# Scaling of u and first sums of the inverse on GpSimd, VectorE's level sum ahead of columns and decays, A0 transposed in step 4

## The diff under test

The scaling of u (`u_part`) goes from VectorE to GpSimd, to the end of other steps, but for the first group of 512 tokens, which stays on VectorE (`first_u`). The first sum of the inverse's upper half (B0 plus identity) leaves VectorE; GpSimd computes both sums in a new `first_sums`, one step later than before, the one from B0 on all 128 partitions, before it writes the lower 64 from A0. On VectorE the second halves of `columns` and `decays` come behind `level`. Tiles with no output of their own are transposed in step 3 (the fourth) and not 2; `x_scale` on GpSimd comes one step earlier.

```diff
@@ -326,7 +326,7 @@
                 def stage(i):
                     return (i, 1) if i < 4 else ((i - 4) % 3, (i - 4) // 3 + 2)
 
-                UP = ((1, 3), (2, 0), (2, 2), (3, 0))
+                UP = ((1, 3), (2, 1), (2, 3), (3, 1))
                 WEIGHT = {16 * NSB + 2 + 2 * w: w for w in range(12)}
 
                 LO, HI = slice(0, 64), slice(64, 128)
@@ -336,6 +336,9 @@
 
                 def own(n):
                     return n >= TPRE
+
+                def flip_step(n):
+                    return 2 if own(n) else 3
 
                 def tile_of(n):
                     s, t = n // 4, n % 4
@@ -484,7 +487,7 @@
                             m.then_inc(s_pkv, 1)
                             e.wait_ge(s_E, n + 1)
                             heads(b6, lambda h: K[:, h, tsl], lambda h: K[:, h, tsl]).then_inc(s_pK, 1)
-                        elif st == 2:
+                        if st == flip_step(n):
                             e.wait_ge(s_A0, n + 1)
                             bt = b6[:].bitcast(BF16)
                             for h in range(4):
@@ -800,15 +803,9 @@
                             if m >= 2:
                                 e.wait_ge(s_pP, m - 1)
                             e.scalar_tensor_tensor(out=flat(A0t[m % 2][:, 4 * i:4 * i + 4, :]), in0=b6[:, 0:512], scalar=-1.0, in1=Em[:], op0=ALU.mult, op1=ALU.mult).then_inc(s_A0, 1)
-                        elif st == 2:
+                        elif st == flip_step(n):
                             e.wait_ge(s_pT, n + 1)
                             e.tensor_copy(out=flat(B0t[m % 2][:, 4 * i:4 * i + 4, :]), in_=b6[:].bitcast(BF16)[:, 0:512]).then_inc(s_B0, 1)
-                        elif st == 3:
-                            e.wait_ge(s_B0, n + 1)
-                            if m >= 2:
-                                e.wait_ge(s_pY21, m - 1)
-                                e.wait_ge(s_Y2, m - 1)
-                            e.tensor_tensor(out=XY[m % 2][HI, 4 * i:4 * i + 4, :], in0=B0t[m % 2][HI, 4 * i:4 * i + 4, HI], in1=ident_b4(HI), op=ALU.add).then_inc(s_XH, 1)
 
                     def pre_own(n):
                         o = n - TPRE
@@ -858,21 +855,15 @@
                             m = e.scalar_tensor_tensor(out=c_, in0=Odn[:, h, :], scalar=orc[:, h:h + 1], in1=c_, op0=ALU.mult, op1=ALU.mult)
                         m.then_inc(s_cat, 1)
 
-                    def u_part(s, i):
-                        v = 4 * s + i
-                        if v < 2:
-                            x_ = x_fm[v]
-                            e.wait_ge(s_xfm[v], 16)
+                    def first_u(i):
+                        if i < 2:
+                            x_ = x_fm[i]
+                            e.wait_ge(s_xfm[i], 16)
                         else:
-                            x_ = xTq[v % 2][:]
-                            e.wait_ge(s_xq[v % 2], 16 * (v // 2))
-                        e.wait_ge(s_b7, B7["rb", s] + 1)
-                        if s >= 2 and i == 0:
-                            e.wait_ge(s_pco, s - 1)
-                            e.wait_ge(s_pj, first_item(s - 1))
-                            if s - 2 >= SPRE - 1:
-                                e.wait_ge(s_us, 16 * (s - 2 - (SPRE - 1) + 1))
-                        e.tensor_tensor(out=uT[s % 2][:, 2 * i:2 * i + 2, :], in0=x_, in1=rbc[:].unsqueeze(1).to_broadcast([128, 2, 512]),
+                            x_ = xTq[i % 2][:]
+                            e.wait_ge(s_xq[i % 2], 16)
+                        e.wait_ge(s_b7, B7["rb", 0] + 1)
+                        e.tensor_tensor(out=uT[0][:, 2 * i:2 * i + 2, :], in0=x_, in1=rbc[:].unsqueeze(1).to_broadcast([128, 2, 512]),
                                         op=ALU.mult).then_inc(s_u, 1)
 
                     def columns(s):
@@ -888,6 +879,8 @@
                         e.tensor_tensor(out=zz[:, 0, :].rearrange("p (t h) -> p t h", t=4), in0=ab_[:, :, 0:4], in1=dtb4, op=ALU.add).then_inc(s_gz, 1)
                         e.tensor_scalar(out=zz[:, 1, :].rearrange("p (t h) -> p t h", t=4), in0=ab_[:, :, 4:8], scalar1=-1.0, scalar2=None, op0=ALU.mult).then_inc(s_gz, 1)
                         e.tensor_copy(out=cc[:, 32:w], in_=b7[:, 32:w]).then_inc(s_b7, 1)
+
+                    def columns_rest(s):
                         e.wait_ge(s_gz, 4 * s + 2)
                         e.scalar_tensor_tensor(out=nz[:], in0=zz[:], scalar=-1.0, in1=zz[:], op0=ALU.mult, op1=ALU.min).then_inc(s_gz, 1)
                         e.tensor_scalar(out=zp[:], in0=zz[:], scalar1=0.0, scalar2=None, op0=ALU.max).then_inc(s_gz, 1)
@@ -908,6 +901,11 @@
                         e.tensor_copy(out=dd[:].rearrange("p a n -> p (a n)"), in_=b7[:, 0:32])
                         e.wait_ge(s_P, s + 1)
                         e.tensor_tensor(out=r_[64:128, 0:w], in0=b7[64:128, 128:128 + w], in1=P[64:128, 0:w], op=ALU.subtract).then_inc(s_b7, 1)
+
+                    def decays_rest(s):
+                        w = 384 if s >= SPRE else 256
+                        P = Pr[s % 2][:].rearrange("p a n -> p (a n)")
+                        r_ = r1[:].rearrange("p a n -> p (a n)")
                         e.wait_ge(s_b7, B7["de", s] + 1)
                         e.tensor_copy(out=P[64:128, 0:w], in_=r_[64:128, 0:w]).then_inc(s_P3, 1)
                         e.wait_ge(s_P3, 2 * s + 1)
@@ -981,10 +979,14 @@
                                 columns(hs // 4)
                             if st == 2 and hs % 4 == 3 and 0 <= hs // 4 < NSB:
                                 decays(hs // 4)
-                            if 0 <= hs // 4 + 1 < NSB and (hs % 4, st) in UP:
-                                u_part(hs // 4 + 1, UP.index((hs % 4, st)))
+                            if hs // 4 == -1 and (hs % 4, st) in UP:
+                                first_u(UP.index((hs % 4, st)))
                             if 0 <= m < T // 2:
                                 level(m, lst)
+                            if st == 2 and hs % 4 == 2 and 0 <= hs // 4 < NSB:
+                                columns_rest(hs // 4)
+                            if st == 2 and hs % 4 == 3 and 0 <= hs // 4 < NSB:
+                                decays_rest(hs // 4)
                             if st == 3 and TPRE <= hs - 5 < T:
                                 pre_own(hs - 5)
 
@@ -997,12 +999,18 @@
                             e.wait_ge(s_sc, s + 1)
                             V = KV[n % 5][:, 4:8, :]
                             e.tensor_tensor(out=V, in0=V, in1=col4(sc[s % 3][:, 2, 4 * t:4 * t + 4]), op=ALU.mult).then_inc(s_vb, 1)
-                        elif st == 3:
-                            X = XY[m % 2][:, 4 * i:4 * i + 4, :]
-                            e.wait_ge(s_A0, n + 1)
-                            if m >= 2:
-                                e.wait_ge(s_pY21, m - 1)
-                            e.tensor_tensor(out=X[LO], in0=A0t[m % 2][LO, 4 * i:4 * i + 4, LO], in1=ident_b4(LO), op=ALU.add).then_inc(s_XL, 1)
+
+                    def first_sums(n):
+                        m, i = n // 2, n % 2
+                        X = XY[m % 2][:, 4 * i:4 * i + 4, :]
+                        e.wait_ge(s_B0, n + 1)
+                        if m >= 2:
+                            e.wait_ge(s_pY21, m - 1)
+                            e.wait_ge(s_Y2, m - 1)
+                        e.tensor_tensor(out=X, in0=B0t[m % 2][:, 4 * i:4 * i + 4, HI], in1=ident_bf[:, HI].unsqueeze(1).to_broadcast([128, 4, 64]), op=ALU.add).then_inc(s_XH, 1)
+                        e.wait_ge(s_A0, n + 1)
+                        e.wait_ge(s_XH, n + 1)
+                        e.tensor_tensor(out=X[LO], in0=A0t[m % 2][LO, 4 * i:4 * i + 4, LO], in1=ident_b4(LO), op=ALU.add).then_inc(s_XL, 1)
 
                     def scale_state(n):
                         s, t, tsl = tile_of(n)
@@ -1029,6 +1037,19 @@
                         e.tensor_tensor(out=xr[:], in0=xms[:], in1=mhalf[:, 0:4], op=ALU.pow).then_inc(s_xr, 1)
                         e.wait_ge(s_xr, s + 1)
                         e.tensor_tensor(out=diag[:], in0=ident4(), in1=col4(xr[:]), op=ALU.mult).then_inc(s_dg, 1)
+
+                    def u_part(s, i):
+                        v = 4 * s + i
+                        x_ = xTq[v % 2][:]
+                        e.wait_ge(s_xq[v % 2], 16 * (v // 2))
+                        e.wait_ge(s_b7, B7["rb", s] + 1)
+                        if s >= 2 and i == 0:
+                            e.wait_ge(s_pco, s - 1)
+                            e.wait_ge(s_pj, first_item(s - 1))
+                            if s - 2 >= SPRE - 1:
+                                e.wait_ge(s_us, 16 * (s - 2 - (SPRE - 1) + 1))
+                        e.tensor_tensor(out=uT[s % 2][:, 2 * i:2 * i + 2, :], in0=x_, in1=rbc[:].unsqueeze(1).to_broadcast([128, 2, 512]),
+                                        op=ALU.mult).then_inc(s_u, 1)
 
                     def softplus_b(s):
                         c0 = gs0(s)
@@ -1113,13 +1134,15 @@
```

(6 more changed lines are left out.)

## The program it belongs to

```python
u = rms_norm(h, mix_norm_gain[layer])
proj = u @ w_in[layer]
...
dqkv = causal_short_conv(dqkv, dn_conv_w[layer])        # 4 taps, silu
dq, dk, dv = jnp.split(dqkv, 3, axis=-1)
...
# gated_delta_rule, chunks of 64, 4 heads of 128
q = l2_norm(q) * (Dk ** -0.5)
k = l2_norm(k)
...
decay = jnp.cumsum(g, axis=-1)
l_mask = jnp.where(tril, jnp.exp(jnp.where(tril, diff, 0.0)), 0.0)
a_strict = jnp.where(strict, jnp.einsum('bhnid,bhnjd->bhnij', k_beta, k) * l_mask, 0.0)
t_mat = a_strict + jnp.eye(CHUNK, dtype=f32)
value = lax.linalg.triangular_solve(t_mat, v_beta, left_side=True, lower=True,
                                    unit_diagonal=True)
k_cumdecay = lax.linalg.triangular_solve(t_mat, k_beta * jnp.exp(decay)[..., None],
                                         left_side=True, lower=True, unit_diagonal=True)
...
def step(S, inp):
    qd, kc, val, att, kt, cd = inp
    v_new = val - jnp.einsum('bhcd,bhde->bhce', kc, S)
    o = jnp.einsum('bhcd,bhde->bhce', qd, S) + jnp.einsum('bhij,bhje->bhie', att, v_new)
    S = S * cd[..., None, None] + jnp.einsum('bhcd,bhce->bhde', kt, v_new)
    return S, o
```

## Baseline

| | us |
|---|---|
| median of 3 runs | 1673.83 |
| lowest, highest | 1662.78, 1782.08 |
| profiled execution, its span on core 3, the slowest | 1662.8 |
| spans of cores 0 to 7 | 1518.1, 1644.4, 1648.3, 1662.8, 1515.3, 1632.0, 1644.4, 1659.7 |

### One profiled run, no edit

How to read it: one execution, slowest core, us unless ns; L and a number is a source line. 1 busy time by engine, 2 the same in 40 slices (tenths; PEclk the granted TensorE clock), 3 DMA queues, 4 the chain that set the end, 5 groups by cost and what they waited for, 6 DMA issues and landing times. The chain is left out here.

```text
span 1662.8 us, 47281 instructions; the slowest of 8 cores (1515.3 to 1662.8 us)
## 1 busy us (share of the span) xinstructions
PE 1405.2 (85%) x17288; PEld 854.3 (51%) x17288; DVE 811.1 (49%) x1497; ACT 884.2 (53%) x1586; POOL 651.4 (39%) x970
## 2 busy tenths in 40 slices
PE   0588888888888888889999876688887599999998
PEld 0245555555555555555555554233443386676663
DVE  1438676767776767676666777323335200000000
ACT  2456666666757676767655666555454252342220
POOL 2433344433443344335433322696431162343240
PEclk9999999999999999999999976799999699999999
DMA  6634232223222322232120121465558501012101
GB/s 202 220 118 123 84 91 78 67 76 91 79 78 65 91 91 66 91 116 77 53 78 3 57 77 49 128 202 182 186 185 294 206 27 62 29 65 77 38 28 63
DMA packets 56980, 165.92 MB, mean 100 GB/s; under 512 B 6048, under 2 KB 6304, under 8 KB 55712
## 3 DMA queue, kind: packets, MB, share of 16 engines
q1 hardware_dynamic: 56736, 162.70, 30.4%
HBM read 145.90 MB, written 16.78 MB: 98 GB/s over the span
## 5 line engine op out<-in xcount | busy, mean ns | idle before, releaser
L576 PE MATMUL ps<-uA,WW 128*128 128x512 bf16 x1120 | 285.0, 385 | 17.0 <-ACT WW L691 17.0
L1817 POOL TENSOR_TENSOR aT<-rz 128x256 bf16<-128x256 f32 x192 | 117.6, 615 | 197.9 <-ACT rz L1763 197.7
L576 PEld LDWEIGHTS ps<-uA,WW 128*128 128x128 bf16 x1120 | 104.9, 99 | 134.8 <-issue 26.1
L750 ACT ACTIVATE thb<-ps 128x512 f32<-128x512 f32 x152 | 90.7, 597 | 135.9 <-PE ps L590 135.4
L590 PE MATMUL ps<-prw,dgw 128*128 128x512 bf16 x560 | 148.5, 388 | 13.3 <-ACT prw L741 11.9
L630 ACT ACTIVATE ABt<-ps 128x1024 bf16<-128x1024 f32 x128 | 130.7, 1021 | 47.0 <-PE ps L386 34.3
L1763 ACT ACTIVATE rz<-ps 128x256 f32<-128x256 f32 x192 | 73.2, 383 | 118.9 <-PE ps L1704 112.4
L1704 PE MATMUL ps<-nT,W1a 128*128 128x256 bf16 x1152 | 129.3, 275 | 1.3 <-ACT nT L1751 1.3
L1704 PEld LDWEIGHTS ps<-nT,W1a 128*128 128x128 bf16 x1152 | 113.7, 99 | 16.8 <-issue 1.7
L786 DVE TENSOR_TENSOR XY<-ps,XY 128x512 bf16<-128x512 f32 x160 | 109.6, 685 | 18.5 <-PE ps L414 17.6
L1105 POOL COPY prw<-prw 128x3 bf16<-128x3 bf16 x140 | 26.8, 191 | 229.3 <-PE ps L590 228.9
(11 more groups left out here) (258 smaller groups left out, 3509.0 us busy)
## 6 DMA issues: line engine op xcount, KB each, us to landing
xTq<-xsT SPq DMA_DIRECT2D x62, 512.0 KB, 4.1
stgA<-w_ff SPq DMA_DIRECT2D x58, 512.0 KB, 5.1
xtok<-xs SPq DMA_DIRECT2D x56, 512.0 KB, 3.5
cqT<-w_in SPq DMA_DIRECT2D x15, 512.0 KB, 5.8
xTq<-w_in SPq DMA_DIRECT2D x12, 512.0 KB, 4.1
xres<-xs SPq DMA_DIRECT2D x12, 512.0 KB, 5.7
out<-xres SPq DMA_DIRECT2D x12, 512.0 KB, 5.9
hn<-out SPq DMA_DIRECT2D x12, 512.0 KB, 4.8
```

The costliest lines, as they stand in the source:

```text
L576: m = e.matmul(bank[:, 0:512], lhsT=Wc(kt, c0, c0 + 128), rhs=U[:, kt, :], start=(kt == 0), stop=(kt == 7))
L750: e.activation(out=thb[NSI[q] % 2][:], in_=ps[q % 2][:, 0:512], func=AF.Tanh, scale=0.5).then_inc(s_th, 1)
L1817: e.tensor_tensor(out=aT[ob % 2][:, ft, :], in0=rz[z % 2][:], in1=rz[z % 2][:], op=ALU.mult).then_inc(s_aT, 1)
```

## Timing with the edit

Change in run time: -2.5%.

| | before | after |
|---|---|---|
| median, us | 1672.14 (4 runs) | 1624.84 (4 runs) |
| lowest, highest | 1662.78, 1782.08 | 1619.63, 1628.45 |
| span of core 3 in the profile | 1662.8 | 1623.8 |

The ratio is 0.9745, 95% interval 0.9709 to 0.9782: 2.55% faster, some 42 us of 1667 (1624.84 divided by the ratio). (Disturbed executions, like the one of 1782.08 us, are left out of the ratio.)

The account below looks back on a forecast made before the run. TensorE bounds the delta stage and gains only idle time: 27, 16 and 9 us of waits make 52, less 10 for new waits, net about 42; from 1673.8 us it predicted 1628 us, range 1604 to 1662.

Parts of the forecast that it names:

- What sets the stage: Delta stage, first 1,040 us of the slowest core: TensorE sets it and can gain only idle time from late results.
- The waits taken away: TensorE's waits in the delta stage: 27 of 29.7 us on Pm, 16 of 26.4 on XY, 9 of 15.5 on the diagonal.
- The early x_scale: GpSimd, one step earlier: takes some 9 of the 15.5 us TensorE waits on the diagonal of x scales.
- The move of u as a cause of the gain: VectorE ahead of Pm and level sum: u to GpSimd, columns and decays behind, together remove 27 and 16 us of waits.
- VectorE beside GpSimd: Slower outcome: GpSimd late, TensorE waits 3 us in 16 groups, VectorE slowed where both read SBUF; near 1715 us, slower 0.06.
- The price on GpSimd: GpSimd in the delta stage: about 2.1 us per part of u, 60 times, 126 us more; it has room.
- What comes back: New waits on ScalarE or in the chain of the state: 10 us taken off the gain.
- The late transpose: Later transpose in the delta stage gives TensorE's wait on A0 more slack, worth a few us.

## Looking back

### Why the prediction was right in its time and wrong in a part of its sum

I had forecast 1628 us; 1624.84 us was measured. The 1628 us do not follow exactly from the sum: a gain of 42 us taken from the stated 1673.8 us gives 1631.8. The parts of the sum did less well than the total.

- **What sets the stage.** I said that TensorE sets the delta stage and can gain only its idle time. For the change as a whole that held: its waits in the stage fell by 41.8 us (133.7 to 91.9) and the stage ended 42.05 us earlier, with its busy time there nearly the same (846.5 and 848.7 us). As a rule it does not hold. With u scaled on VectorE behind the level sum, TensorE's busy time for the same matmuls was 830.2 us, at a mean granted clock of 1.00 from 60 to 800 us against 0.97.
- **The waits taken away.** I took 27 us from the wait on Pm, 16 us from that on the level sums, 9 us from that on the diagonal of x scales. The traces show 20.6, 18.6 and 13.9 us, together 53.1 us against my 52. The wait on A0 went too, 6.4 us before; it did not return when all tiles were transposed in the third step again.
- **The early x_scale.** With it alone put back, the kernel took 1636.71 us (ratio 0.9811 against 0.9745), 11 us slower, and the wait was 17.9 us again. The mechanism was right; the term, 9 us, was somewhat low.
- **The move of u as a cause of the gain: this step failed.** I took the 27 and 16 us for two moves together: u no longer on VectorE in front of Pm, and the second halves of columns and decays behind the level sum. With u put back on VectorE, in its old place, the kernel took 1628.21 us, ratio 0.9747: the move of u brings nothing that can be told from zero. It does cut the waits on Pm and the level sums, from 22.3 and 13.1 us to 9.1 and 7.8 us, but it raises the wait on B0 from 7.0 to 23.2 us; and of the 8.0 us of waits that it saves in all, TensorE's busy time takes back 7.4 (841.3 to 848.7 us, granted clock 0.98 to 0.97).
- **VectorE beside GpSimd.** I named VectorE's slowing where both read SBUF as a risk, only within the outcome of a slower kernel, and gave it no term in the sum. A 32-element instruction with both inputs in SBUF, just ahead of B0, went from 225 to 1334 ns in the mean, 17.7 us in 16 times; where it was traced it ended with GpSimd's scaling of u and the instruction behind that. The Trainium skill, "SBUF — State Buffer", section "Who interferes with whom", says that a VectorE instruction with two SBUF inputs contends with a GpSimd instruction that reads SBUF, and that the later of the two is blocked until the first is through. The trace agrees that the later one is blocked; its hold went further, to the end of two GpSimd instructions here and of three in the kernel with the first sums back on VectorE.
- **The price on GpSimd.** I reckoned 2.1 us for a part of u, 126 us in all. It took 2354 ns, 141.2 us in 60 times, and the first sums took 41.6 us more than before (86.4 against 44.8). GpSimd had the room: TensorE's waits for it are small after the change, 1.6 us for the diagonal and 3.4 us for the squares.
- **What comes back.** I had set aside 10 us for new waits. The one on B0 alone is 23.2 us, and another on B0 is 4.1 us. That the total still came out near rests on waits in the chain of the state that I did not count and that went as well: on its operands Rb (8.5 to 2.0 us), Vw (5.5 us before, none after) and Sbf (5.0 to 1.4 us). That is luck, not a right term. Rb's wait is also 2.4 us where the first sums alone are moved, and 8.5 us again where u and the first sums are both put back, so it goes with the first sums.
- **The late transpose.** I called it worth a few us; put back alone, it costs 7 us (1633.31 us). The reason is not that I gave: the wait on A0 is not what returned. TensorE's wait on ScalarE's copy of a projection rose from 12.8 to 41.1 us. In the place traced ScalarE came late to that copy because it waited for the same held instruction; how much of the rise that makes is not shown.

The main cause of the 42 us is the new order of work, not the move of u to another engine. With u and the first sums both left as before, and only the level sum ahead of the second half of columns and decays, x_scale a step earlier and the transpose a step later, the kernel took 1639.43 us, ratio 0.9852: about 25 of the 42 us (its interval, 0.9777 to 0.9928, makes that 12 to 37; on core 3 the stage ended 27.5 us earlier). Of TensorE's waits there the one on the diagonal of x scales fell by 13.9 us, that on the level sums by 8.2, on A0 by 6.4 and on Pm by 5.1 us, while waits on B0 of 7.0 and 4.1 us came. Undone singly in the changed kernel, the order cost 12 us, x_scale 11 us, the transpose 7 us; the first and the last of these include the instruction held beside GpSimd, and so are no clean price of the move alone.

The rest, some 14 to 17 us, comes from the first sums on GpSimd: that is the distance between the kernel with u alone put back (0.9747, 0.9719 to 0.9775) and the one with both put back (0.9852, 0.9777 to 0.9928). The intervals leave little more than its sign, but on core 3 the stage ends 14.0 us apart and TensorE's waits are 13.9 us apart (99.9 and 113.8). Added to the kernel before with nothing else, the same move brings 3 us (0.9981, interval to 1.0004): TensorE's waits fell there by 10.0 us, and its busy time rose by 6.9 us. One difference between the two places was not tested apart: with the late transpose a first sum on VectorE stands right behind the copy of B0 (VectorE idle 12.7 us ahead of it, 803 ns in the mean, against 2.0 us and 621 ns in the kernel before), so part of the 14 to 17 us may be worth only together with the late transpose.

That u on GpSimd is harmful where it stands, and not merely idle, was shown by scaling it on VectorE at the new steps, behind the level sum. The kernel took 1616.7 us (0.9695), and core 3 went from 1623.8 to 1599.7 us, with the waits on Pm, the level sums and B0 all below 10 us (8.8, 9.2, 5.8). But TensorE's waits in all fell by only 7.7 us of the 25.1 by which the stage ended earlier; the other 18.5 us are TensorE's busy time (848.7 to 830.2 us). In the changed kernel TensorE was busy for 2.44 of 4 us where it waited for B0, and in the next 4 us the granted clock was 0.70; of 185 such stretches 25 had a clock under 0.95, with u on VectorE behind the level sum 4.

Open: how the 14 to 17 us of the first sums divide between the time they took in VectorE's order, their being held there beside GpSimd, and the late transpose. No kernel separated these. Open too is which waits are followed by a lower clock.

### What to carry to other kernels

Before work goes to another engine, try to put it behind the result that the busiest engine waits for, on the engine where it is: here, with u kept on VectorE behind the level sum, it beat the move to GpSimd by 8 us, and by 24 us on the core that had been the slowest, most of that in TensorE's busy time at a higher granted clock. So compare TensorE's busy time for the same matmuls beside its waits: a table of waits alone shows 7.7 of those 24 us. When work goes to GpSimd, look for VectorE instructions with two SBUF inputs in the same steps, however small: here their price was what GpSimd had running, not their own length, and everything behind them in VectorE's order, and on engines that they feed, can pay too. Undo the parts of a change one at a time and also in pairs: here the single undoings add up to 60 us of a 42 us gain, as the parts cover for one another.

### What the runs showed of the hardware that was not expected

- A VectorE instruction held beside GpSimd did not get its turn between two GpSimd instructions that followed each other closely. The 64x256 sum took 4.03 us across three of them (0.66, 2.35 and 1.04 us, ended at 480.65 us, the sum at 480.80 us), and 0.29 us alone. The 128x32 instruction took 1.41 us to the end of the second, and 192 ns in the mean where u was on VectorE.
- A VectorE instruction with one input in PSUM and one in SBUF, the level sum, was not touched: it took 685 ns in the mean before and 688 ns after, beside 164 us more of busy GpSimd.
- Scaling 128x1024 float32 to bfloat16 took GpSimd 2354 ns, VectorE 1219 ns in the median of the kernel before (1498 ns in the mean: it too was slower at times, up to 2577 ns); twice GpSimd's 1036 ns for half the elements, float32 to float32, would be 2.07 us.
- The same matmuls of the delta stage, some 13,155 of them, kept TensorE busy for 830.2 us in one order of the other engines' work and for 855.2 us in another, at a mean granted clock of 1.00 and 0.96 from 60 to 800 us.
